# Attention units of a decoder layer in the reverse order of query blocks

**Profile.** The page is one execution under the profiler, slowest core; times in us unless marked ns, Lnnn a source line. Parts: engine busy times, 40 slices in busy tenths (PEclk is TensorE's granted clock), DMA queues, the critical chain, the costliest instruction groups (busy, mean ns, idle before and its releaser), DMA issues.

```text
span 838.4 us, 11417 instructions; the slowest of 8 cores (833.9 to 838.4 us)
## 1 busy us (share of the span) xinstructions
PE 676.0 (81%) x3180; PEld 301.3 (36%) x3242; DVE 440.4 (53%) x570; ACT 422.7 (50%) x710; POOL 303.3 (36%) x291
## 2 busy tenths in 40 slices
PE   1577956787887975788888888897999999999970
PEld 0222322333443433333344333442444444444430
DVE  4533255672554044777777888870222222225997
ACT  0254545365453445577677777778322222224552
POOL 4422212353443114333222222111344444443996
PEclk9989978998998978799999999999999999999995
DMA  8922021430112200000000000000022223351774
GB/s 257 303 62 65 20 75 26 150 104 7 70 51 76 64 37 1 1 1 1 1 1 1 1 2 1 1 2 0 1 101 101 101 100 101 102 176 48 243 246 166
DMA packets 23932, 60.10 MB, mean 72 GB/s; under 512 B 2112, under 2 KB 11840, under 8 KB 23744
## 3 DMA queue, kind: packets, MB, share of 16 engines
q1 hardware_dynamic: 23440, 58.92, 21.4%
q10 hardware_dynamic: 432, 0.45, 0.2%
HBM read 48.85 MB, written 8.39 MB: 68 GB/s over the span
## 4 chain that ended last, share of the span: by engine, by line
PE 62%; DVE 15%; issue 8%; POOL 6%; ACT 5%; DMA 3%; DVEq 0%; ACTq 0%; SPq 0%; POOLq 0%
PE ps L565 28%; DVE mx L1104 6%; PE ps L732 6%; PE ps L750 6%; PE ps L763 4%; PE ps L677 3%; PE ps L786 3%; PE ps L790 3%; POOL xTb L556 2%; ACT tmp L912 2%; PE ps L802 2%; POOL small L551 1%; PE ps L573 1%; ACT tmp L918 1%; DMA col<-columns 1%
## 5 line engine op out<-in xcount | busy, mean ns | idle before, releaser
L1104 DVE TENSOR_REDUCE mx<-ps 128x2 f32<-128x1024 f32 (+1 forms) x160 | 177.6, 1117 | 81.8 <-PE ps L737 60.5
L565 PE MATMUL ps<-xTb,wbf 128*128 128x512 bf16 x876 | 201.7, 384 | 12.7 <-DVE ZA L1061 7.6
L912 ACT ACTIVATE tmp<-ps 128x512 bf16<-128x512 f32 (+1 forms) x320 | 160.5, 531 | 62.1 <-PE ps L750 31.9
L750 PE MATMUL ps<-qT,kT 97*128 97x512 bf16 (+1 forms) x320 | 113.8, 356 | 25.2 <-ACT tmp L912 21.3
L565 PEld LDWEIGHTS ps<-xTb,wbf 128*128 128x128 bf16 x896 | 88.1, 99 | 119.8 <-issue 17.6
L732 PE MATMUL ps<-kT,qT 96*128 96x512 bf16 (+1 forms) x320 | 100.1, 371 | 16.1 <-DVE mx L1104 14.2
L763 PE MATMUL ps<-tmp,Vp 128*128 128x512 bf16 (+3 forms) x300 | 105.2, 352 | 3.5 <-POOL tmp L511 3.0
L511 POOL TENSOR_TENSOR tmp<-identb,nm 128x512 bf16<-128x512 bf16 x32 | 33.3, 1041 | 177.3 <-DVE nm L1109 177.3
L1121 DVE SCALAR_TENSOR_TENSOR Vp<-Vp,ps 128x512 f32<-128x512 f32 x32 | 22.0, 688 | 126.7 <-PE ps L790 122.8
L526 POOL TENSOR_TENSOR kT<-Vp 128x512 bf16<-128x512 f32 x32 | 40.6, 1268 | 91.6 <-DVE Vp L1123 91.6
L928 ACT ACTIVATE Vp<-ps,bmh 128x512 f32<-128x512 f32 x32 | 22.0, 687 | 85.3 <-PE ps L565 82.6
(11 more groups left out here) (130 smaller groups left out, 933.5 us busy)
## 6 DMA issues: line engine op xcount, KB each, us to landing
wst<-w_g SPq DMA_DIRECT2D x36, 512.0 KB, 3.7
qT<-x SPq DMA_DIRECT2D x16, 512.0 KB, 4.4
out<-xTb SPq DMA_DIRECT2D x16, 512.0 KB, 2.9
wst<-w_o SPq DMA_DIRECT2D x8, 512.0 KB, 4.1
wst<-xTc SPq DMA_DIRECT2D x6, 512.0 KB, 8.5
qT<-xTc SPq DMA_DIRECT2D x6, 512.0 KB, 9.7
kT<-xTc SPq DMA_DIRECT2D x4, 512.0 KB, 8.8
wst<-w_v SPq DMA_DIRECT2D x4, 512.0 KB, 5.4
```

Of the source, the lines that this page charges most:

```text
L565: i = e.matmul(dst, lhsT=lhsT[:, dk, :], rhs=xTb[:, dk, ts(tc)], start=dk == 0, stop=dk == 7)
L750: i = e.matmul(ps[:, slot % 2, c0:512], lhsT=kT[0:97, h, j * 128:(j + 1) * 128], rhs=qT[0:97, h, c * 512 + c0:(c + 1) * 512], start=True, ...
L912: e.activation(out=PT[slot % NP][:, c0:512], in_=ps[:, slot % 2, c0:512], func=AF.Exp, scale=QSCALE).then_inc(a_exp, 1)
L1104: e.tensor_reduce(out=mx[u % 3][:, 2 * i:2 * i + 2, seg], in_=ps[:, b:b + 2, 0:wide], axis=X, op=ALU.max).then_inc(v_max, 1)
```

**Old kernel.**

| | before |
|---|---|
| time, median of 3 runs | 855.97 us (854.89 to 857.02) |
| profiled execution: its time / its span | 840.1 / 838.4 us |
| TensorE matmuls busy | 676.0 us (81%) |
| VectorE busy | 440.4 us (53%) |
| ScalarE busy | 422.7 us (50%) |
| GpSimd busy | 303.3 us (36%) |
| mean granted TensorE clock | 0.941 to 0.944 |

**Computes.**

```python
h = x @ w_in + b_in            # latents, k_pe, z_a, u, v, z_b, g_a, g_b
s = einsum('bqhd,bkhd->bhqk', q[:, start:end], k[:, :end]) * scale
p = softmax(where(causal, s, -inf))
y_a = einsum('bhqk,bkhd->bqhd', p, v) * silu(z_a)
y_b = spatial_gating(u, v, ...) * silu(z_b)
merged = sigmoid(g_a) * (y_a @ w_oa) + sigmoid(g_b) * (y_b @ w_ob)
x = layer_norm(ALPHA * x + merged @ w_out)
```

**Patch.** The list of units starts with the last 512 queries (c = 3) and ends with the first 512 (c = 0). The merge's wait for the attention outputs was for those of its own block and is now for all of them.

```diff
-UNITS = [(c, h) for c in range(NT) for h in range(8)]
+UNITS = [(c, h) for c in (3, 2, 1, 0) for h in range(8)]
...
                     w.wait_ge(g_cast, g_in[14 + 3 * m])
-                    w.wait_ge(g_ya, 8 * tc + 8)
+                    w.wait_ge(g_ya, 32)
                     w.wait_ge(v_m, 2 * (it - 2) + 1)
```

**Outcome.** The kernel now needs 1.4% more time.

| | before | after |
|---|---|---|
| time, median of 20 runs each | 855.08 us (838.71 to 922.54) | 863.21 us (848.48 to 929.17) |
| ratio, 95% interval | | 1.0135 (1.0082 to 1.0188) |
| span of an undisturbed core (core 7) | 836.5 us | 844.2 us |
| first reduction of the attention (L1104) to first product of the merge on VectorE (L1121), core 7 | 295.6 us | 303.2 us |

The change made the kernel slower, by 1.35%, and the interval leaves no doubt of the direction. In some executions one die runs at a lower clock and takes longer whatever the kernel; the execution profiled after the change is one, so its rows are read from core 7 of the die that was not disturbed, against core 7 of before. The spans differ by 7.7 us on that pair, and the stretch in the last line of the table holds 7.6 of them.

A forecast was written before the change was run, and what follows sets the result against it. It took TensorE, VectorE and ScalarE as all near their limits in long units, total work unchanged, so uncovered ends decide: +16 - 12 + 1 + 1, about +6 us, giving 861.5 us, range 853 to 869.

The forecast's parts named there:

- The start: Before any score exists: uncovered sweeps go from four, 4 us in all, to sixteen, some 20 us: +16 us.
- The end: Last two units, without sweeps: long ones at 10.1 us each become short ones at an estimated 4 us: -12 us.
- The units between: Between the ends: six units carry sweeps of a neighbouring length, at about the same cost; +1 to +2 us in all.
- The clock: TensorE: probably two recoveries from the lower clock, after the VectorE-bound start and at the merge: +1 us.
- The stricter wait for the outputs: At the merge: the wait for the last outputs should hide under the first 16 gate projections.
- The way it could have ended faster: Long units beside six sweeps fall to 10.1 us, medium likewise: six times about 1.5 us back, near 852 us.

**Why the prediction was right in direction and range, and where it was off.**

The forecast was 861.5 us, 5.5 us slower, in a range of 853 to 869. The measured median is 863.21 us, the ratio to before 1.0135 (1.0082 to 1.0188), which is 7 to 16 us of 855.08, and 7.6 us on one undisturbed core of each profile. That the number came within 2 us is in part luck: the end gave back 3.5 us more than forecast, and the units between and the clock cost about 5 us more.

Attention is cut into units of 512 queries and one head, long ones (c = 3) to short ones (c = 0); a sweep is one of the passes for the row maxima that each unit needs ahead of its scores, a pair of score matmuls and a VectorE reduction, and is uncovered where no other unit's work runs beside it.

The main cause of the slowdown has two parts, a larger one of the clock (5.5 of 8.9 us) and a smaller one of the order itself (3.4). The first is the lower TensorE clock. After the change TensorE stood at 0.50 to 0.56 of full from 300 to 325 us, and at 0.50 again when the merge began. Matmuls whose results nobody reads, put in at both ends to keep TensorE busy, took the changed kernel's ratio from 1.0135 to 1.0065, and left the kernel before at 0.9987 (0.9970 to 1.0005). The other part is the order itself, seen where the clock held: the stretch from the first reduction of the attention to the merge's first product was 296.1 us on such a core of the changed kernel with these filler matmuls, 292.7 us on average in the kernel before with them, so 3.4 us. Without them it was 303.1 against 294.2 us on average, 8.9 us; the clock thus accounts for 5.5. The other cores of the changed kernel with fillers lost part of the clock still, 297.4 to 299.1 us. The fillers take some time of their own (the first short unit of the kernel before 10.0 us with them, 9.6 without), so the split is not exact.

**The start, sixteen uncovered sweeps instead of four, forecast +16 us.** Right: 4.2 us became 20.4 us. With the clock held it was 18.6. Putting two long units in front of an otherwise old order lengthened the stretch by 18.4 us, so the long start is a real cost by itself.

**The end, two sweepless long units replaced by two short ones, forecast -12 us.** Right in kind: 11.5 + 9.3 us became 3.6 + 1.7, so -15.5. The short units were taken at 4 us each, and the very last takes 1.7. But putting two short units behind an otherwise old order gained nothing (842.3 us against 839.4; the stretch 294.5 us against 294.2): the long unit ahead of them took 13.7 us, with TensorE waiting 1.34 us for the row maxima of a short unit, and there the clock fell.

**The units between, forecast +1 to +2 us.** Under-sized. Of the 7.6 us, the start holds +16.2, the end -15.5 and the merge's slow first gates +2.5; the thirty units between hold the other +4.4. The prediction looked only at the six units that carry the sweeps of a neighbouring length. It left out that the two long units taken from the end now stand among those with sweeps, and that two short ones have left them: six long and eight short units became eight long and six short. With fillers in both kernels (core 7) the long units with sweeps took 28.1 us more for that and the short ones 16.3 less, while the two middle lengths, beside fewer sweeps, took 3.5 and 3.4 less: +4.9 us at full clock, which with +14.0 for the sweeps and -15.6 for the end makes the order's cost (3.3 us on this core). The filling of the pipeline is no part of it: the first long unit took 17.1 us, and 15.2 at full clock, against 11.8 to 12.8 for the next ones, but the first short unit of the kernel before took 9.6 us, and 10.0 at full clock, against 4.3 to 6.7 for the next four.

**The clock, forecast two recoveries for +1 us.** The mechanism was right, both places were right, the size was not; this is the term that was furthest off. On core 7, filled against unfilled, it is 1.8 us in the sweeps, 1.8 in the long units, 1.2 in the short units at the end and 2.5 in the first gates (6.07 us for sixteen matmuls instead of 3.61), together some 7 us; the kernel before loses 1.5 us on average in its own short units (294.2 to 292.7). So the net is 5.5 us instead of 1. The prediction priced the recovery where TensorE sets the pace, but not that the sweeps slow down as well. It also took the 0.54 of full at 335 to 340 us for the clock just after the short units; on that core they last until 353.9 us, so the window lies among them, and the kernel before had its low clock there.

**The stricter wait for the outputs, forecast hidden.** Right: the matmuls that wait for them follow the gates without idle time, and with the gates at full clock the last copy to the first product takes 6.6 us as before.

**The way it could have ended faster, long units falling to their sweepless 10.1 us.** It did not: the long units that carry six sweeps took 12.4 and 11.4 us on core 7 (with eight 11.8 to 12.8), and the c = 2 units with four 10.0 and 8.8 (with six 9.6 to 10.3). The 10.1 us were no floor to fall to: copy to copy the two sweepless units took 11.5 and 9.3, and the 9.3 is the very last unit, beside which no next one starts.

What stays open: why some cores held the clock behind the same fillers and others did not, and so what the changed kernel would take with a clock that holds everywhere. No run shows it.

**What to carry to other kernels.**

In a software pipeline that runs one stage ahead, the order of the units decides which stage stands uncovered at each end. Sum both ends, not the one that gets better: here +16.2 us stood against -15.5 us. Then count the units between by what they carry: a unit that leaves an end does not vanish, it is only beside other work (+4.4 us here). Then add what the sparse ends do to TensorE's clock, and price the sparse stretch itself and the first dense work behind it at the lower clock (sixteen matmuls 6.07 us instead of 3.61). A few matmuls whose results nobody reads are a cheap test of that share.

**What the runs showed of the hardware.**

- The clock fell to 0.50 in a stretch where TensorE was never idle for more than 1.05 us at a time, waiting between pairs of score matmuls for VectorE (core 7 after, 297 to 317 us).
- Two extra 128x512 matmuls per sweep held it at 1.00 through all sixteen sweeps on the cores shown, but at the hand-over to the first scores it fell on some cores (0.68 at 320 to 325 us on core 3) and not on others (1.00 on core 7), in one execution of the same program. The first copy then stood between 33.8 and 36.8 us after the first reduction.
- A reduction of 128x1024 took 1.23 us at either clock, but the first seven reductions (six of that size, one half as wide) took 7.83 us beside the slow TensorE and 7.48 us beside the fast one, and the wait ahead of the eighth was 0.87 us against 0.42.
